# The two scan directions half a step apart on every engine instead of side by side

**Profiler page.** One profiled execution on the slowest core, in us unless ns is written; L12 is line 12 of the kernel. 1 busy time (PEld: TensorE's weight loads), 2 busy tenths in 40 slices (PEclk: granted clock), 3 DMA queues, 4 the chain that ended last, 5 costly groups with the idle time before them and its releaser, 6 DMA issues.

```text
span 4485.2 us, 39146 instructions
## 1 busy us (share of the span) xinstructions
PE 3358.3 (75%) x11012; PEld 1776.8 (40%) x11012; DVE 3219.7 (72%) x7113; ACT 1077.0 (24%) x2687; POOL 2133.5 (48%) x1816
## 2 busy tenths in 40 slices
PE   6688786777777777765686697856777777777776
PEld 4345564424333323324442366633343333333222
DVE  2368687768868868967767477958688687688555
ACT  2102443122122122123312134511222222222211
POOL 0107665454444444466657465635444444445433
PEclk8899778888988998988698898878899899989999
DMA  8979768799999999999899796677999999999998
GB/s 307 367 272 404 285 231 301 288 357 396 406 420 399 411 421 398 409 403 399 313 354 348 276 375 225 233 286 249 413 394 412 416 400 410 416 395 414 422 421 346
DMA packets 355545, 1613.66 MB, mean 360 GB/s; under 512 B 48720, under 2 KB 94160, under 8 KB 226048
## 3 DMA queue, kind: packets, MB, share of 16 engines
q0 software_dynamic: 241920, 1342.28, 75.4%
q1 hardware_dynamic: 109152, 266.68, 16.0%
q10 hardware_dynamic: 4256, 2.20, 0.2%
HBM read 1571.72 MB, written 39.30 MB: 359 GB/s over the span
## 4 chain that ended last, share of the span: by engine, by line
DVE 32%; DMA 27%; PE 26%; issue 8%; POOL 3%; ACT 2%; SPq 1%; DVEq 0%; ACTq 0%; POOLq 0%
DMA big<-in_experts,big 20%; DVE big L1626 10%; PE bank L2319 10%; PE bank L2293 3%; DVE big L1612 3%; PE bank L2064 3%; PE bank L2264 2%; POOL big L2454 2%; DMA big<-in_peer_u,big 2%; PE bank L2059 1%; DVE big L1527 1%; DVE big L1525 1%; DMA big<-in_w_in 1%; DVE big L1524 1%; DVE big L1526 1%
## 5 line engine op out<-in xcount | busy, mean ns | idle before, releaser
L2319 PE MATMUL bank<-big 128*128 128x512 f32 x4056 | 2063.4, 657 | 684.7 <-ACT big L1925 639.6
L1626 DVE CUSTOM_DVE_ANT_0 big<-big 128x1024 f32<-128x1024 f32 x1280 | 1548.9, 1229 | 492.6 <-DMA big<-in_experts,big 422.5
L2454 POOL DMA_INDIRECT big<-in_experts,big x880 | 1051.2, 1195 | 1258.6 <-PE bank L2319 1106.7
L2319 PEld LDWEIGHTS bank<-big 128*128 128x128 f32 x4056 | 804.8, 208 | 1867.3 <-issue 1000.2
L2460 POOL DMA_INDIRECT big<-in_peer_v,big x400 | 487.6, 1219 | 395.6 <-PE bank L2319 207.1
L2451 POOL DMA_INDIRECT big<-in_peer_u,big x400 | 466.0, 1165 | 377.6 <-issue 287.3
L1925 ACT ACTIVATE big<-big 128x128 f32<-128x128 f32 x1014 | 362.1, 396 | 801.8 <-DVE big L1597 686.3
L1931 ACT ACTIVATE big<-big 128x2 f32<-128x2 f32 x640 | 130.3, 204 | 1490.6 <-DVE big L1626 1460.7
L1612 DVE SCALAR_TENSOR_TENSOR big<-big 128x1024 f32<-128x1024 f32 x257 | 330.1, 1285 | 16.7 <-DMA big<-in_peer_v,big 3.2
L2064 PE MATMUL bank<-big 128*128 128x256 f32 x960 | 221.3, 391 | 25.1 <-DMA big<-in_w_in 17.5
L2059 PE MATMUL bank<-big 128*128 128x128 f32 (+1 forms) x768 | 220.0, 446 | 1.8 <-DVE big L1229 1.3
(11 more groups left out here) (255 smaller groups left out, 3036.2 us busy)
## 6 DMA issues: line engine op xcount, KB each, us to landing
big<-in_w_ada SPq DMA_DIRECT2D x24, 2048.0 KB, 12.7
big<-in_w_in SPq DMA_DIRECT2D x48, 1024.0 KB, 9.1
big<-modd SPq DMA_DIRECT2D x34, 512.0 KB, 21.8
big<-in_w_out SPq DMA_DIRECT2D x16, 1024.0 KB, 15.3
big<-in_peer_wq SPq DMA_DIRECT2D x16, 1024.0 KB, 28.9
big<-in_experts,big POOLq DMA_INDIRECT x880, 10.6
y_d<-big SPq DMA_DIRECT2D x20, 512.0 KB, 7.1
big<-y_d SPq DMA_DIRECT2D x20, 512.0 KB, 11.2
```

The lines of the kernel that those rows point to most:

```text
L1626: v_.tensor_tensor_reduce(ring[:, j, 0:D], ring[:, j, 0:D], EU[it % 2], 1.0, 0.0, ALU.mult, ALU.add, DOT[:, n % 16:n % 16 + 1]).then_inc(e ...
L2319: i = mm(ps[4 + h][:, :], DG[:, q % DIAGS * P:(q % DIAGS + 1) * P], ring[:, n % RING, D + 512 * h:D + 512 * h + 512], start=first, stop=last)
L2454: g_.indirect_dma_start(ring[:, n % RING, :], None, io["experts"], offset(N)).then_inc(e_gat[n % RING], 16)
```

**Timings so far.**

- time, median of 3 runs: 4492.02 us (4489.72 to 4495.4)
- profiled execution, its own time: 4486.99 us
- span of its profile: 4485.2 us
- TensorE (PE) busy: 3358.3 us, 75%
- VectorE (DVE) busy: 3219.7 us, 72%
- ScalarE (ACT) busy: 1077.0 us, 24%
- GpSimd (POOL) busy: 2133.5 us, 48%
- granted TensorE clock, mean: 0.881 of full speed

**Computes.**

```python
o_f, s_f = _gla_scan(q, k, v, la[:, :, 0], st_gla[:, 0])
o_b, s_b = _gla_scan(_flip(q), _flip(k), _flip(v), _flip(la[:, :, 1]), st_gla[:, 1])
...
h_f, c_f, n_f, m_f = _mlstm_scan(q, k, v, ig[:, :, 0], lf[:, :, 0], ...)
h_b, c_b, n_b, m_b = _mlstm_scan(_flip(q), _flip(k), _flip(v), ...)
...
y_f, z_f = _ssd_scan(x, dt[:, :, 0], a[0], bm, cm, st_ssd[:, 0])
y_b, z_b = _ssd_scan(_flip(x), _flip(dt[:, :, 1]), a[1], _flip(bm), _flip(cm), st_ssd[:, 1])
...
act = jax.nn.gelu(jnp.einsum('thkd,td->thk', jnp.take(pu, ib, axis=0), xb), approximate=False) * gb
return jnp.einsum('thk,thkd->td', act, jnp.take(pv, ib, axis=0))
```

**Modification.** Each step is split into one tick for each direction, with half the weight. In the scans of four tiles the ticks of direction 1 stand eight steps behind those of direction 0: an engine does step 8 of direction 0, then step 0 of direction 1, and so on. At the head of the scan eight steps of direction 0 stand alone, and at the end eight steps of direction 1. In the one-tile scans of the context the directions stay beside each other. On every engine the loop over the tiles becomes a function `way(d)` for one direction, and the two are merged by tick; the operations are the same. On ScalarE the order of operations within direction 1 becomes that of direction 0. SyncE's loads, TensorE, VectorE and GpSimd are changed in the same way as what is shown.

```diff
@@ -98,7 +98,15 @@
 def scan_ticks(r):
 
     l, tiles = GROUPS[r]
-    return [(("sc", r, "go"), 3.0), *((("sc", l * TILES + s, name), 2.3) for s in tiles for name in SCAN), (("sc", r, "met"), 0.1)]
+    steps = [(l * TILES + s, name) for s in tiles for name in SCAN]
+    behind = len(SCAN) // 2 if len(tiles) > 1 else 0
+    ticks = [(("sc", r, "go"), 3.0)]
+    for i in range(len(steps) + behind):
+        for d, n in ((0, i), (1, i - behind)):
+            if 0 <= n < len(steps):
+                it, name = steps[n]
+                ticks.append((("sc", it, f"{name}.{d}"), 1.15))
+    return ticks + [(("sc", r, "met"), 0.1)]
 
 
...
 ]
-S_ACT0 = [
+S_ACT = [
     "ea", "da0", "da1", "eb", "kd", "rx4", "rx5", "rx6", "rx7", "ex1", "rx0", "rx1", "rx2", "rx3", "ex0", "kt",
     "qb", "kmd", "em", "dm0", "dm1", "me0", "me1", "me2", "me3", "me", "yg",
-]
-S_ACT1 = [
-    "ea", "da0", "da1", "eb", "kd", "rx4", "rx5", "rx6", "rx7", "ex1", "kt", "qb", "rx0", "rx1", "rx2", "rx3",
-    "ex0", "kmd", "em", "dm0", "dm1", "me0", "me1", "me2", "me3", "me", "yg",
 ]
 S_PE = ["sum", "cum", "g4r", "km", "qk", "kdt", "gb", "ssd", "att", "ups", "upg", "upm", "mli", "gla"]
 S_POOL = ["xd", "xw", "sns", "vw", "snm"]
...
@@ -1317,12 +1320,13 @@
                 ve.wait_ge(sem_tri, 64)
                 ve.sem_inc(passed, 1)
                 both = (0, 1)
-                for k, s in enumerate(tiles):
-                    it = l * TILES + s
-                    links = [linker(ve, s_dve[d], it) for d in both]
-                    yield TICK["sc", it, "k1"]
-                    for d in both:
-                        b, L = sc[d], links[d]
+
+                def way(d):
+                    for k, s in enumerate(tiles):
+                        it = l * TILES + s
+                        L = linker(ve, s_dve[d], it)
+                        yield TICK["sc", it, f"k1.{d}"]
+                        b = sc[d]
                         b0 = ps[SB[d][0]]
                         cs = b["CS"]
@@ -1332,9 +1336,8 @@
                         ve.wait_ge(s_la[d].sem, s_la[d].at(it, "la"))
                         L("g4", v_.tensor_tensor(b["G4"], b["TK"][:, TV_W + NDIR:TV_W + NDIR + 4], cs[:, 128:132], ALU.subtract))
                         L("ng", v_.tensor_scalar(b["NG"], b["G4"], -1.0, None, ALU.mult), hold=False)
-                    yield TICK["sc", it, "k3"]
-                    for d in both:
-                        b, L = sc[d], links[d]
+                        yield TICK["sc", it, f"k3.{d}"]
+                        b = sc[d]
...
@@ -1438,6 +1435,8 @@
                             q, c = slice(GDK * h, GDK * h + GDK), slice(S_GLA + HD * h, S_GLA + HD * h + HD)
                             L(f"sg{h}", v_.scalar_tensor_tensor(sn[q, c], st[q, c], b["EA"][q, 20:21], b1[q, 390:454],
                                                                 ALU.mult, ALU.add), hold=False)
+
+                yield from merged(way(0), way(1))
 
             def stats(link, tag, x, st6, mv):
 
@@ -1809,30 +1808,31 @@
                 yield TICK["sc", r, "go"]
                 go(ae, "sc", r)
                 both = (0, 1)
...
-                for s in tiles:
-                    it = l * TILES + s
-                    links = [linker(ae, s_act[d], it) for d in both]
-
...
-                        b, L = sc[d], links[d]
+
+                def way(d):
+                    for s in tiles:
+                        it = l * TILES + s
...
@@ -1841,16 +1841,12 @@
                             L(f"da{g}", a_.activation(b["DA"][q, :], cs[q, 144 + 4 * g:148 + 4 * g], ACT.Exp), hold=False)
                         L("eb", a_.activation(b["EB"], cs[:, 0:P], ACT.Exp), hold=False)
                         L("kd", a_.activation(b["KD"], cs[:, 0:P], ACT.Exp, bias=cs[:, 152:153], scale=-1.0), hold=False)
-                    spread(0, 1)
-                    spread(0, 0)
-                    yield TICK["sc", it, "k4"]
-                    blocks(0)
-                    spread(1, 1)
-                    blocks(1)
-                    spread(1, 0)
-                    yield TICK["sc", it, "k7"]
-                    for d in both:
-                        b, L = sc[d], links[d]
+                        spread(1)
+                        spread(0)
+                        yield TICK["sc", it, f"k4.{d}"]
+                        blocks()
+                        yield TICK["sc", it, f"k7.{d}"]
...
@@ -2108,12 +2104,13 @@
                 pe.sem_inc(passed, 1)
                 both = (0, 1)
                 i4 = ident[0:4, 0:4]
-                for n, s in enumerate(tiles):
-                    it = l * TILES + s
-                    marks = [marker(s_pe[d], it) for d in both]
-                    yield TICK["sc", it, "k0"]
-                    for d in both:
-                        b, M = sc[d], marks[d]
+
+                def way(d):
+                    for n, s in enumerate(tiles):
+                        it = l * TILES + s
+                        M = marker(s_pe[d], it)
+                        yield TICK["sc", it, f"k0.{d}"]
+                        b = sc[d]
...
```

More of the change, by code:

```diff
@@ L565, in build @@
         s_dve = [mk(f"s_dve{d}", [S_DVE] * ALL) for d in (0, 1)]
-        s_act = [mk(f"s_act{d}", [(S_ACT0, S_ACT1)[d]] * ALL) for d in (0, 1)]
+        s_act = [mk(f"s_act{d}", [S_ACT] * ALL) for d in (0, 1)]
         s_pe = [mk(f"s_pe{d}", [S_PE] * ALL) for d in (0, 1)]
@@ L962, in scan @@
                     load_tv(d, first[d])
-                for k, s in enumerate(tiles):
-                    it = l * TILES + s
-                    p, last = scan_step(it)[2:]
-                    if not last:
-                        q = scan_step(it + 1)[2]
-                        yield TICK["sc", it, "k4"]
-                        for d in both:
+                def way(d):
+                    for k, s in enumerate(tiles):
+                        it = l * TILES + s
+                        p, last = scan_step(it)[2:]
+                        if not last:
+                            q = scan_step(it + 1)[2]
+                            yield TICK["sc", it, f"k4.{d}"]
                             sp.wait_ge(s_dve[d].sem, s_dve[d].at(it, "g4"))
@@ L977, in scan @@
                             load_la(d, q[d])
-                        yield TICK["sc", it, "k11"]
-                        for d in both:
+                            yield TICK["sc", it, f"k11.{d}"]
                             sp.wait_ge(s_pe[d].sem, s_pe[d].at(it, "ssd"))
@@ L983, in scan @@
                             load_c(d, q[d])
-                        yield TICK["sc", it, "k14"]
-                        for d in both:
+                            yield TICK["sc", it, f"k14.{d}"]
                             sp.wait_ge(s_pe[d].sem, s_pe[d].at(it, "ups"))
@@ L988, in scan @@
                             load_tx(d, q[d])
-                        yield TICK["sc", it, "k15"]
-                        for d in both:
+                            yield TICK["sc", it, f"k15.{d}"]
                             sp.wait_ge(s_pe[d].sem, s_pe[d].at(it, "mli"))
@@ L997, in scan @@
                             load_tv(d, q[d])
-                    else:
-                        yield TICK["sc", it, "k15"]
-                    for d in both:
+                        else:
+                            yield TICK["sc", it, f"k15.{d}"]
                         sp.wait_ge(s_act[d].sem, s_act[d].at(it, "yg"))
@@ L1353, in scan @@
                                                   ALU.subtract), hold=False)
-                    yield TICK["sc", it, "k5"]
-                    for d in both:
-                        b, L = sc[d], links[d]
+                        yield TICK["sc", it, f"k5.{d}"]
+                        b = sc[d]
                         b0 = ps[SB[d][0]]
@@ L1386, in scan @@
                         L("em3", v_.tensor_tensor(ema[:, 12:16], b["MB"], b["GG8"][:, 4:8], ALU.subtract), hold=False)
-                    yield TICK["sc", it, "k9"]
-                    for d in both:
-                        b, L = sc[d], links[d]
+                        yield TICK["sc", it, f"k9.{d}"]
+                        b = sc[d]
                         ve.wait_ge(s_act[d].sem, s_act[d].at(it, "ex0"))
@@ L1408, in scan @@
                         L("ys1", v_.tensor_tensor(b["Y"][:, 512:], b["Y"][:, 512:], ps[SB[d][2]][:, :], ALU.add), hold=False)
-                    yield TICK["sc", it, "k13"]
-                    for d in both:
-                        b, L = sc[d], links[d]
+                        yield TICK["sc", it, f"k13.{d}"]
+                        b = sc[d]
                         ve.wait_ge(s_pe[d].sem, s_pe[d].at(it, "att"))
@@ new lines, in way, with spread, blocks @@
+                def way(d):
+                    for s in tiles:
+                        it = l * TILES + s
+                        L = linker(ae, s_act[d], it)
+                        def spread(q):
+                            b = sc[d]
```

(45 more changed lines are left out.)

**Predicted.** VectorE and TensorE in turn were taken to bound the two sample-tile scans; nine half-tile slots, 7 x 25 + 2 x 20 = 215 us against 222.7, gain 8 us per scan, 16 in both, giving 4476 us, range 4448 to 4508.

**After the run.** The kernel now needs 0.80% more time.

| | before | after |
|---|---|---|
| time, median | 4493.71 us (4489.72 to 4503.67, 4 runs) | 4529.32 us (4526.73 to 4538.85, 4 runs) |
| ratio, 95% interval | | 1.0080 [1.0061, 1.0098] |
| profiled execution, its own time | 4486.99 us | 4538.85 us |
| span of its profile | 4485.2 us | 4537.0 us |

The change made the kernel slower by 36 us in the medians. The two profiled executions lie 52 us apart; the one after is the slowest of its four runs, so its parts add up to more than the medians show.

What follows compares the result with a forecast made beforehand.

Steps and rivals of the forecast that it cites:

- VectorE and TensorE take turns, and the gain is VectorE's idle time: Sample-tile scans: two engines set the pace in turn, VectorE busy 45.44 and 42.65 us of 50; only its idle time is winnable.
- Seven slots with both directions at 25 us each: Each sample-tile scan after the change: seven half-tile slots bound by VectorE's work, estimated 23 us, taken as 25 with waits.
- 222.7 us before, in each scan: Sample-tile scan before, from k3 of the first tile at 522.70 to the last's end at 745.37; about 27.8 us per half tile.
- The predicted 215 us: Each sample-tile scan after the change: 7 x 25 + 2 x 20 us, against 222.7 before, a gain of 8 us.
- Two outer slots of 20 us: First and last half-tile slots of each scan: one direction alone, bound by its latency, estimated 20 us each from 18.5 for k3 to k7.
- The way to the other side: In-order engines let one direction's late step delay the other; slots stay 27.8 us, scans take 235, time 4516 us; slower 0.26.

**Why the prediction was wrong.**

The main cause of the loss is the end of each scan. With the offset, direction 1 still has its last half tile to do when direction 0 is done: its last state update came 21.0 and 25.4 us behind that of direction 0, where side by side, before the change, it came 4.6 us behind. Over both scans this lag grew by 37.2 us. In the same two profiled executions the scans grew by 57.5 us and the kernel by 51.9 us (35.6 us in the medians). The other 20 us lie in direction 0, which took 463.7 us over both scans instead of 443.4. Runs with other offsets, in otherwise the same code, tell the two apart (us over both scans, from one profiled execution each):

| offset in steps | lag of direction 1 | direction 0 | scans longer by | profiled execution longer by | median time, ratio to before |
|---|---|---|---|---|---|
| kernel before | 9.2 | 443.4 | | | |
| 0 | 10.4 | 450.9 | 8.7 | 7.6 | 1.0010 [0.9986, 1.0033] |
| 4 | 23.3 | 457.2 | 27.9 | 25.1 | 1.0061 [1.0038, 1.0085] |
| 8 (the change) | 46.4 | 463.7 | 57.5 | 51.9 | 1.0080 [1.0061, 1.0098] |
| 12 | 62.3 | 460.7 | 70.4 | 72.8 | 1.0133 [1.0115, 1.0150] |

With no offset the kernel took as long as before. The lag grows with the offset and the time with the lag, while what direction 0 loses stays at 14 to 20 us, of which 8 us stand there without an offset too. In the steady part the offset of twelve puts the same steps of the two directions against each other as the offset of four, and their losses were still 63 and 27 us, so the loss goes with the length of the end.

**VectorE and TensorE take turns, and the gain is VectorE's idle time.** In the steady part (three tiles, from step k5 of direction 0 in the first tile to k5 in the last) VectorE was idle 15% and 8% of the two scans before, and 17% and 18% after. The idle time was there, but none of it was won.

**Seven slots with both directions at 25 us each.** This is the step that failed. The prediction cut the scan after the change into nine slots of half a tile, seven with both directions at 25 us and two outer ones with one direction at 20. Half a tile of both directions took 28.1 us after, against 27.5 us before, both measured over the steady parts of both scans. The estimate took VectorE's work as the bound and added little for waits: the 23 us that it gave are 24.2 by its own figures (45.44 of 50, over 53.3 us, halved), so that 25 left less than 1 us for waits. It looked at engines as shares that can be packed together. What passes through them is each direction's own chain of 16 steps, and the order of work on an engine ties the two chains to each other. The trace after shows such a tie: step k13 of direction 1 stands behind k5 of direction 0 on VectorE, and TensorE's step k14 waits for it.

That the order on the engines can set the pace is shown: with only the order changed in which the steps of the two directions are merged, and the same offset and operations, direction 0 took 99 us longer over both scans. That a better order would give the 25 us is not shown: a milder change of that order brought direction 0 to 448.5 us over both scans, against 463.7 after the change and 443.4 before, and the kernel's time moved only from 1.0080 to 1.0073 of the kernel before, within the intervals. What bounds the steady part stays open.

**222.7 us before, in each scan.** The prediction read this from the first scan and took it for both. Its start, 522.70, is step k3 of direction 1; VectorE's timeline before has k3 of direction 0 (L1341) earlier, and in the second scan at 2737.33:

```profile
514.57 0.43 DVE L1341 TENSOR_TENSOR big<-bank,big 128x256 f32<-128x256 f32 x1 [1.55 <-PE bank L2139]
522.62 0.40 DVE L1341 TENSOR_TENSOR big<-bank,big 128x256 f32<-128x256 f32 x1
...
2737.33 0.41 DVE L1341 TENSOR_TENSOR big<-bank,big 128x256 f32<-128x256 f32 x1
```

From there to the last state update (its end at 746.92 and 2930.40) the scans took 232.4 and 193.1 us, 425 together. The predicted 215 us twice are 430. So had every slot come out as forecast, the sum over both scans would still have won next to nothing (in the run without an offset the two stretches took 434 us); in the second scan half a tile took 25.3 us already before the change.

**Two outer slots of 20 us.** The end was sized about right: 21.0 and 25.4 us against 20. The sum held it in full; what did not come was the gain in the seven slots that was to pay for it.

**The way to the other side.** The prediction named it: if the seven slots stay at 27.8 us, the time is 4516 us. Half a tile stayed at 28.1 us, the direction was this one, and the time was 4529 us. The range, which ended at 4508 us, left out a case that had been worked out in the text and that needed nothing but no gain.

**TensorE's clock.** In the end the granted clock was 0.74 and 0.66 in the mean of its two levels, 1.2 and 2.4 GHz, below the steady part's 0.79; TensorE waits there for VectorE between its groups, up to 4.0 us at a time. With matmuls added that nobody reads the clock in the end rose to 0.93, but the end still took 23.2 and 22.1 us, and the kernel 1.0104 [1.0053, 1.0154] of the kernel before. The Trainium skill, "TensorE: Matmul & The Clock Gate", Part 1, has it that activity releases the throttle; the rise to 0.93 agrees. Ten of the added matmuls take 2.2 to 2.3 us on the chain of waits, and each end has thirty, so the clock may account for an estimated 7 us of each end at most, and not for the rest.

**What to carry to other kernels.**

An offset between two chains is paid at the end of every loop: here offsets of four, eight and twelve steps left direction 1 on average 11.6, 23.2 and 31.1 us behind in each scan. So it needs many iterations; with four tiles a loop, half a tile is an eighth of the loop. Price that first, as a sure loss, read the time before in every loop that the change touches, and take the steady gain as zero unless the trace shows that the engine's idle time is not the latency of the chain itself. Two chains side by side can already hide each other's waits: here half a tile of both took 27.5 us before, while direction 1 without the other needed 21 to 25 us for half a tile.

**What the runs showed of the hardware.**

- Order alone was worth 99 us in two scans of together some 460 us, with the same number of instructions on each engine: the kernel with the changed merge has 11012 on TensorE, 7113 on VectorE, 2709 on ScalarE and 1816 on GpSimd, as the changed kernel has.
- A higher granted clock did not shorten the path when it was bought with work on the path: 0.93 instead of 0.74 and 0.66, for 30 added matmuls of about 0.22 us each in each end, left the ends at 45.3 us over both scans against 46.4.
- ScalarE's busy time grew by 31.0 us, with 22 more instructions. All of them are table loads, 262 instead of 240 at 1283 ns each, together 28 us; 11 of them stand before the expert work's activation and 11 before those of the scan, as the two now change places more often. The loss does not follow their number: with the offset at four and twelve steps there were 252 and 250 loads, and losses of 27 and 63 us.
